# A two-block transformer kernel in float32: products of constants in PE's waits, narrow projections with the weights held, the scan's order, and two norms folded

**Trace summary.** The page is one execution under the profiler, slowest core; times in us unless marked ns, Lnnn a source line. Parts: engine busy times, 40 slices in busy tenths (PEclk is TensorE's granted clock), DMA queues, the critical chain, the costliest instruction groups (busy, mean ns, idle before and its releaser), DMA issues.

```text
span 3619.0 us, 41231 instructions
## 1 busy us (share of the span) xinstructions
PE 3482.1 (96%) x16578; PEld 2884.2 (80%) x16578; DVE 2155.5 (60%) x4286; ACT 599.0 (17%) x1256; POOL 11.1 (0%) x12
## 2 busy tenths in 40 slices
PE   7999999989999999999989999999899999999999
PEld 5888876768888888888668888867578865888887
DVE  6665748757665666555336545544246476677754
ACT  2000023231000010001231000023311134012110
POOL 0000000000000000000000000010000000000000
PEclk9999989989999999999999999999899999999999
DMA  6434412203434434332102222221122211222222
GB/s 247 150 125 148 160 61 86 73 36 109 150 126 148 154 134 146 113 118 86 51 30 76 93 82 88 88 83 66 55 70 90 75 64 47 90 73 93 82 88 76
DMA packets 62085, 355.68 MB, mean 98 GB/s; under 512 B 6292, under 2 KB 15124, under 8 KB 32276
## 3 DMA queue, kind: packets, MB, share of 16 engines
q1 hardware_dynamic: 61895, 353.05, 27.7%
HBM read 350.77 MB, written 9.34 MB: 100 GB/s over the span
## 4 chain that ended last, share of the span: by engine, by line
PE 89%; DVE 6%; issue 3%; ACT 1%; DMA 1%; DVEq 0%; SPq 0%; ACTq 0%
PE turn L415 39%; PE lin L415 30%; PE lin L362 6%; PE lin L453 4%; PE turn L362 1%; PE score L1414 1%; PE out L1397 1%; PE lin L450 1%; PE turn L1382 1%; PE out L415 1%; DVE normed_sums L544 1%; PE out L809 1%; PE turn L453 1%; PE score L600 1%; DVE work L795 0%
## 5 line engine op out<-in xcount | busy, mean ns | idle before, releaser
L415 PE MATMUL turn<-normed_sums,weight_ring 128*128 128x256 f32 x3880 | 912.9, 381 | 0.0
L415 PEld LDWEIGHTS turn<-normed_sums,weight_ring 128*128 128x128 f32 x3880 | 742.3, 191 | 102.4
L415 PE MATMUL lin<-normed_T,weight_ring 128*128 128x256 f32 x2176 | 511.0, 386 | 10.9 <-ACT normed_T L750 6.7
L415 PEld LDWEIGHTS lin<-normed_T,weight_ring 128*128 128x128 f32 x2176 | 416.3, 193 | 71.4 <-issue 13.8
L480 DVE TENSOR_TENSOR products<-products,lin 128x512 f32<-128x512 f32 x182 | 125.1, 687 | 527.8 <-PE lin L415 492.2
L415 PE MATMUL turn<-arena,weight_ring 128*128 128x256 f32 x1650 | 383.8, 383 | 0.0
L415 PE MATMUL lin<-arena,weight_ring 128*128 128x256 f32 x1576 | 360.5, 381 | 0.8 <-issue 0.8
L415 PEld LDWEIGHTS turn<-arena,weight_ring 128*128 128x128 f32 x1650 | 315.3, 192 | 43.0
L415 PEld LDWEIGHTS lin<-arena,weight_ring 128*128 128x128 f32 x1576 | 299.3, 191 | 42.3 <-issue 2.0
L415 PE MATMUL lin<-normed_sums,weight_ring 128*128 128x256 f32 x1312 | 323.2, 384 | 6.0 <-DVE normed_sums L544 6.0
L415 PEld LDWEIGHTS lin<-normed_sums,weight_ring 128*128 128x128 f32 x1312 | 250.9, 192 | 45.3 <-issue 7.2
(11 more groups left out here) (310 smaller groups left out, 3386.6 us busy)
## 6 DMA issues: line engine op xcount, KB each, us to landing
weight_ring<-in_up SPq DMA_DIRECT2D x110, 1024.0 KB, 4.8
arena<-in_ada SPq DMA_DIRECT2D x54, 768.0 KB, 4.4
weight_ring<-in_down SPq DMA_DIRECT2D x40, 1024.0 KB, 4.9
normed_T<-in_ada SPq DMA_DIRECT2D x36, 768.0 KB, 4.8
weight_ring<-in_down SPq DMA_DIRECT2D x20, 768.0 KB, 4.3
weight_ring<-in_dil_qk SPq DMA_DIRECT2D x9, 1024.0 KB, 4.8
weight_ring<-in_hyb_qk SPq DMA_DIRECT2D x8, 1024.0 KB, 4.8
weight_ring<-in_xbc SPq DMA_DIRECT2D x6, 1024.0 KB, 4.8
```

What stands on the lines that cost most here:

```text
L415: last = pe.matmul(o[:, n * H:(n + 1) * H], weight_block(slot, pairs, block, kp), op(kind, kp0 + kp), start=opens and n == 0 and kp == kps ...
```

**Old kernel.**

| | before |
|---|---|
| median of 3 runs | 3616.0 us (3602.89 to 3620.48) |
| profiled execution, its own time | 3620.8 us |
| profiled execution, span | 3619.0 us |
| mean granted TensorE clock | 0.973 |
| PE busy | 3482.1 us (96%) |
| DVE busy | 2155.5 us (60%) |
| ACT busy | 599.0 us (17%) |
| mean load of the 16 DMA engines' queue 1 | 27.7% |

**Task.**

```python
h = first_block(x, c, positions, ...)         # ends in _rmsnorm(h, final_g)
# second_block(h):
u = rmsnorm(x, ln1_g[i])
proj = u @ w_in[i]                            # q k v pool_in z xbc dt gates
y_a = dilated_attention_mixer(q, k, v, rel_bias) @ w_a[i]
y_b = pool_mixer(pool_in, pool_w[i], pool_scale[i]) @ w_b[i]
y_c = ssd_mixer(z, xbc, dt_raw, ...) @ w_c[i]
x = x + merged @ w_o[i]
# in ssd_mixer:
xbc = jax.nn.silu(causal_dwconv(xbc, conv_w, conv_b))   # xs | Bm | Cm
dt = jax.nn.softplus(dt_raw + dt_bias)                  # 16 heads: a narrow projection
cb = jnp.einsum("bclgn,bcsgn->bcgls", Cc, Bc)
states = jnp.einsum("bclgn,bgecl,bclgep->bcgepn", Bc, decay, xc)
```

**Modification.**

- `keep_busy` issues n products of the identity with 256 columns of constants, into a PSUM bank that is free at that moment. It is called in the prologue, behind the sums of squares and the spreading of each norm's tail, at the last pair of each attention, ahead of some waits, behind the scan's state products, and in the spreading between the networks.
- `project_few` makes the narrow projections (20 and 16 outputs) with the weights as the stationary operand and 512 tokens moving; `turn_few` transposes the result back. Before, the tokens were stationary in four tiles, and 20 or 16 columns moved.
- In the scan, the slabs of B and C come first, dt's chain starts behind the first slab, the last slab's products stand between, and the values are transposed by halves.
- `renorm` scales the residual once with both gains and both inverse roots in one operation; the residual's own scaling moves behind the first attention jobs (`scale_residual`).
- The first of the four tail sums moves ahead of the last product group; some condition-vector groups move by one place.

```diff
@@ -361,6 +362,11 @@
         def mm(pe, o, l, r, k, last):
             return pe.matmul(o, l, r, start=(k == 0), stop=(k == last))
 
+
+        def keep_busy(pe, bank, n, lo=H):
+            for _ in range(n):
+                pe.matmul(bank[:, lo:lo + H], C("ident"), cst[:, 0:H], start=True, stop=True, skip_group_check=True)
+
         def copy_job(s, c, dst, w=T, rows=P, **kw):
 
             o = bank_wait(s, c)
...
@@ -622,17 +628,23 @@
                 for h in range(2):
                     sum_half(pe, h, half(scaled_sums[:, 0, :], h), at=2)
 
+        def tail_sum_pe(pe, c, n, final=False):
+            m, h = TAIL[n]
+            per = 2 if final else 1
+            pe.wait_ge(tail_squares, c["tail"] + per * (n + 1))
+            if final:
+                sum_half(pe, h, tail_tile(tail_scaled, n), last=n >= 2, at=2)
+            ins = sum_half(pe, h, tail_tile(tail_sq, n), last=n >= 2)
+            if n >= 2:
+                ins.then_inc(sumsq_summed, 1)
+
         def tail_sums_pe(pe, c, final=False):
-            per = 2 if final else 1
-            for n, (m, h) in enumerate(TAIL):
-                pe.wait_ge(tail_squares, c["tail"] + per * (n + 1))
-                if final:
-                    sum_half(pe, h, tail_tile(tail_scaled, n), last=n >= 2, at=2)
-                ins = sum_half(pe, h, tail_tile(tail_sq, n), last=n >= 2)
-                if n >= 2:
-                    ins.then_inc(sumsq_summed, 1)
-            c.add("tail", 4 * per)
+            for n in range(1, 4):
+                tail_sum_pe(pe, c, n, final)
+            c.add("tail", 8 if final else 4)
             spread_pe(pe, c)
+            if not final:
+                keep_busy(pe, score[0], 3)
 
         def tail_act(s, c, final=False):
...
@@ -929,8 +941,11 @@
         def prologue_pe(pe, c):
             pe.wait_ge(const_loaded, 16)
             pe.wait_ge(cond_ready, 1)
+            keep_busy(pe, score[1], 4)
             pro_sums_pe(pe, 2)
+            keep_busy(pe, score[1], 6)
             pro_sums_pe(pe, 3)
+            keep_busy(pe, score[1], 7)
             pe.wait_ge(pro_taken, 1)
             pro_sums_pe(pe, 4)
             pe.wait_ge(onehot_loaded, 16)
...
@@ -1366,11 +1385,16 @@
             units = [u for pair in pairs for u in pair]
             return units, [(n, q) for n, u in enumerate(units) for q in range(len(u["parts"]))]
 
-        def attend_pe(pe, c, kind, pairs, fill, start=lambda p: None, values=None, outs=2):
+        def attend_pe(pe, c, kind, pairs, fill, start=lambda p: None, values=None, outs=2, busy=None):
 
             (units, order), pair0, head0 = in_order(pairs), c.n["pair"], c.n["head"]
             per = len(order) // len(pairs)
             for t in range(kind.steps(order)):
+                alone = busy is not None and t >= busy
+                if alone and t == busy:
+                    after(pe, lin_taken[1], c["bank1"])
+                if alone:
+                    keep_busy(pe, lin[1], 2, 0)
                 if 0 <= t - kind.lag < len(order):
                     at = t - kind.lag
                     n, q = order[at]
...
@@ -1386,6 +1410,8 @@
                     at = t - kind.lag - 1
                     n, q = order[at]
                     parts = units[n]["parts"]
+                    if alone:
+                        keep_busy(pe, lin[1], 1, 0)
                     pe.wait_ge(pT_ready, 2 * (pair0 + at + 1))
                     if at % per == 0:
                         after(pe, head_taken, head0 + outs * (at // per))
...
@@ -1540,6 +1566,23 @@
                     pe.wait_ge(u_ready, arriving + k + 1)
                 project_part(pe, c, w, rhs, k, **kw)
 
+
+        few = W[:, 8, :]
+
+        def project_few(pe, c, w, lhs, width):
+            o = bank_open(pe, c)
+            for k in range(len(lhs)):
+                last = mm(pe, o[0:width, :], w(k), lhs[k], k, len(lhs) - 1)
+            bank_close(c, last, note="few")
+
+        def turn_few(pe, c, width):
+            c.wait_mark(pe, "few")
+            o = bank_open(pe, c)
+            for b in range(QT):
+                last = pe.transpose(o[:, b * width:(b + 1) * width], few[0:width, b * P:(b + 1) * P],
+                                    C("ident", width, width=width))
+            bank_close(c, last)
+
         def project_rows_part(pe, c, w, lhs, tiles, width, k, **kw):
 
             o = bank_open(pe, c) if k == 0 else lin[bank_of(c)]
...
@@ -1751,10 +1794,11 @@
                 w = ring[:, slot, 0:SLAB].rearrange("p (k n) -> p k n", k=KT)
                 project(e, c, lambda k: w[:, k, 0:128], u_tiles, arriving=c.n["u"], note="iq0")
                 tiles_seen(c, "u")
-                project(e, c, lambda k: w[:, k, 128:256], u_tiles, note="iq1")
                 slot = take_slab(e, c)
                 ws = ring[:, slot, 0:KT * 20].rearrange("p (k n) -> p k n", k=KT)
-                project_rows(e, c, lambda k: ws[:, k, :], u_tiles, range(QT), 20)
+                project_few(e, c, lambda k: ws[:, k, :], u_tiles, 20)
+                project(e, c, lambda k: w[:, k, 128:256], u_tiles, note="iq1")
+                turn_few(e, c, 20)
                 rotate_pe(e, c, raw[0], "rot16", "iq0")
                 project(e, c, lambda k: w[:, k, 256:384], u_tiles, note="ik")
                 rotate_pe(e, c, raw[1], "rot16", "iq1")
...
@@ -1791,10 +1835,11 @@
                         c.add("foxrow")
                         e.wait_ge(foxrow_ready, c["foxrow"])
                     else:
+                        keep_busy(e, outp[1], 2)
                         c.add("rope", 2)
                         e.wait_ge(roped, c["rope"])
                 attend_pe(e, c, by_unit, [pair_units(p) for p in range(8)],
-                          in_pair(lambda p, t: fill_pe(e, c, p, t), 8), start, outs=1)
+                          in_pair(lambda p, t: fill_pe(e, c, p, t), 8), start, outs=1, busy=7 * STEPS)
 
                 c.banks(0, 1, 2, 3)
                 c.n["mixed"] = c["head"] - KT
...
@@ -2027,6 +2074,7 @@
                         group_sums_pe(e, c, 3, sums[:, 0, :])
                     elif name == "qr":
                         group_spread_pe(e, c)
+                        keep_busy(e, score[0], 4)
                         c.add("u", 3)
                         e.wait_ge(u_ready, c["u"])
                     for k in range(n):
...
@@ -2042,7 +2090,7 @@
                     c.add("rope")
                     e.wait_ge(roped, c["rope"])
                 attend_pe(e, c, by_unit, [mla_units(p) for p in range(4)],
-                          in_pair(lambda p, t: mla_step_pe(e, c, p + 1, t), 3), start, "v1")
+                          in_pair(lambda p, t: mla_step_pe(e, c, p + 1, t), 3), start, "v1", busy=3 * STEPS)
 
                 c.banks(0, 1, 2, 3)
                 c.n["mixed"] = c["head"] - KT
...
@@ -2122,6 +2170,15 @@
             return sp, pe, act, dve
 
 
+
+
+        both_g = gs[:, 0, :]
+
+        def scale_residual(v):
+            for k in range(KT):
+                v.scalar_tensor_tensor(out=hT[:, k, :], in0=hT[:, k, :], scalar=V("final_g", k, 1), in1=rinv, op0=ALU.mult,
+                                       op1=ALU.mult).then_inc(residual_scaled, 1)
+
         def renorm():
 
             def pe(e, c):
...
@@ -2147,14 +2205,16 @@
                 e.wait_ge(second_root, 1)
                 for h in range(2):
                     ins = e.reciprocal(second_roots[h], second_roots[h])
+                vlink(e, c, ins)
+                for h in range(2):
+                    ins = e.tensor_tensor(second_roots[h], second_roots[h], roots[h], ALU.mult)
                 ins.then_inc(second_ready, 1)
+                vlink(e, c, e.tensor_tensor(both_g, V("final_g"), V("ln1"), ALU.mult))
                 rinv_there(e, c)
                 e.wait_ge(second_spread, 1)
 
                 def scale_tile(k):
-                    vlink(e, c, e.scalar_tensor_tensor(out=hT[:, k, :], in0=hT[:, k, :], scalar=V("final_g", k, 1),
-                                                       in1=rinv, op0=ALU.mult, op1=ALU.mult))
-                    e.scalar_tensor_tensor(out=uT[:, k, :], in0=hT[:, k, :], scalar=V("ln1", k, 1), in1=second_rinv,
+                    e.scalar_tensor_tensor(out=uT[:, k, :], in0=hT[:, k, :], scalar=both_g[:, k:k + 1], in1=second_rinv,
                                            op0=ALU.mult, op1=ALU.mult).then_inc(u_ready, 1)
                 for kp in range(4):
                     scale_tile(2 * kp)
...
@@ -2293,7 +2354,7 @@
                     def fill(t):
                         for name, k, last in steps(p + 1, t):
                             dil_part_pe(e, c, p + 1, name, k, last)
-                    attend_pe(e, c, by_part, [dil_units(p)], fill, values="v")
+                    attend_pe(e, c, by_part, [dil_units(p)], fill, values="v", busy=0 if p == pairs - 1 else None)
                 c.banks(0, 1, 2, 3)
                 slab_pe(e, c, u_op)
                 slot = take_slab(e, c)
...
```

(150 more changed lines are left out.)

14 lines of the change are left out of this document (10 added, 4 removed).

**Effect.** New time over old: 0.9879, so faster.

| | before | after |
|---|---|---|
| median | 3616.3 us (4 runs, 3602.89 to 3620.48) | 3570.43 us (4 runs, 3569.9 to 3570.9) |
| ratio | | 0.9879, 95% interval 0.9854 to 0.9905 |
| span of the profiled execution | 3619.0 us | 3568.8 us |
| mean granted TensorE clock | 0.973 | 0.994 |

The account below looks back on a forecast made before the run. TensorE was taken to bound the kernel, losing time to idling and low clock. Gains of 12, 10, 10, 7 and 8 us make 47 us; less 5 us, the forecast was 3574 us, range 3545 to 3602 us.

Parts of the forecast that it names:

- Attention: Last pairs of the attentions: products of constants fill waits for VectorE; 12 us counted from two stretches' clock loss and idle time.
- Norms' tails: Behind the norms' tails: the change was counted to win 10 us.
- Narrow projections: Hybrid mixer's and scan's narrow projections: 512 columns an instruction take back 10 of 16 us of clock loss.
- The two norms in one product: Before the second block: halving the scaling chain gains 7 us, from 4.4 us idle and 5 us of clock loss.
- The scan's order: Scan stage: the new order gains 8 us, from 8 us idle and 3.6 us of clock loss.
- Products that outlast their wait: Products of constants that delay real work, and clock drops that stay: an estimated 5 us taken off the gain.
- The side that would have made the kernel slower: Products at low clock before ready work: some 80 cost 0.4 us each, ending at 3640 us; slower by over 0.5%: 0.05.

**Why the prediction was right, and which of its terms were not.**

The forecast was 3574 us, and 3570.4 us were measured. Its reading of the kernel holds: TensorE loses time by waiting and by running at 1.2 GHz after waits, and the change gets at both. The 46 us have no single source. With all products of constants removed from the changed kernel it took 3591.2 us, so they are worth 20.8 us, the largest part. With the scan stage put back it took 3580.9 us (10.4 us), and with the hybrid mixer's narrow projection and the two norms put back 3582.1 us (11.7 us). So the main cause stands on two legs: products of constants that keep TensorE at 2.4 GHz where it has real work next, and reordered work that takes away waits and a stretch at low clock.

The three numbers sum to 42.9 of the 46 us, but that is closer than the parts are known. In the profiled executions the changed kernel is 8.6 us ahead of the kernel before when the second norm's spread starts, and gains 41.6 us behind that point. There the three parts show 11.0, 8.6 and 10.9 us in their own stages, 30.5 us together. The other 11 us were not isolated: the first of the four tail sums, which moved ahead of the last product group, was not tried alone, and parts that each shift where the clock falls need not add up. Nor is the first part a firm gain. Two kernels whose TensorE work is the changed kernel's up to the second norm's spread reached it 3.3 and 5.1 us later than the changed kernel.

Point by point:

- **Attention, forecast 12 us: mis-sized.** The forecast took the low clock and the idle time of two stretches, 36 us together, and counted a third. Without these products the kernel took 3574.9 us, 4.5 us more, and that is not clear of the noise: its four times run from 3567.9 to 3576.1 us. The step in the last pair of the dilated attention lasts 8.99 us with them and 9.07 us without, because VectorE's chain sets it. The mean clock fell from 0.994 to 0.987 in that run, 25 us of the span, and 4.5 us were paid. Most of what was paid stands behind an attention and not in it: the first output product behind the hybrid mixer's took 2.08 us without them and 1.13 us with them.
- **Norms' tails, forecast 10 us: right.** Without the three products behind each tail the kernel took 3583.6 us, 13.2 us more, at a clock of 0.990. That is 14 us of clock for 13 us of time. About 4 of the 13 us may not be the tails': they stand in a stretch where a wait for a sum of the condition vectors was longer too (3.58 against 2.01 us).
- **Prologue, forecast nothing: open.** Without its 17 products the kernel took 3576.0 us, 5.6 us more. The forecast read clock losses from the recorded clock, and that stands at 1.00 there in the kernel before, whose matmuls yet took twice as long (four of 33x512 in 3.60 us against 1.89 us after). So there was something to gain that the forecast did not see. But in a trace of a kernel that keeps the 17 products the same four took 3.53 us, and its first norm's spread started at 40.4 us, as late as without them (40.5 us) and not at 35.4 us as in the changed kernel. How much of the 5.6 us these products earn stays open.
- **Narrow projections, forecast 10 us for both: right.** The hybrid mixer's gave 4.6 us by its stage in the trace. In the scan, the stage put back showed 10.19 us for 64 narrow instructions and 3.76 us for the eight products behind them, against 7.04 us and 1.99 us: 4.9 us. Together nearly 10 us.
- **The two norms in one product, forecast 7 us: right.** It gave 6.3 us by its stage.
- **The scan's order, forecast 8 us: mis-sized.** It took 3.5 us of waits away. The whole stage with its narrow projection gave 10.4 us by the median and 8.6 us by its stage, where the forecast's terms, 5 for the projection and 8 for the order, make 13 us.
- **Products that outlast their wait, minus 5 us: right in kind, its size not measured.** The first products behind the fourth norm start 3.04 us after the last spread instead of 2.12 us, because the products of constants ahead of them ran at 1.2 GHz and took 2.77 us. They cost less than they save there. In the dilated attention they cost more: it lasted 196.3 us with them and 195.2 us without.

So the sum came out near partly by luck. The attention was forecast 7.5 us too high and the scan's order 4.5 us too high. Against that stand 3 us more at the tails, a prologue that was not in the sum (up to 5.6 us), and the rest of the gain that no experiment accounts for. The side that would have made the kernel slower, products that do not hold the clock and stand before ready work, occurs in places, as behind the fourth norm, but does not prevail: the mean clock rose from 0.973 to 0.994. Its price was also worked out on too few products and does not come out: 80 at 0.4 us are 32 us, which from 3616 us gives 3648 and not 3640 us, and the changed kernel has 131 of them.

The Trainium skill's page "TensorE: Matmul & The Clock Gate" (Terms) prices the time at low clock as that time times the share of pulses left out. An estimate by that rule is 25 us for the fall from 0.994 to 0.987 in the attentions; the run without those products measured 4.5 us, and the measurement decides. At the norms' tails the rule and the run agree (14 and 13.2 us).

**What to carry to other kernels.**

Price a stretch at low TensorE clock by what ends each of its steps: at full value where TensorE is fed and nothing else holds it back, as behind the norms here, and near zero where another engine's chain sets the step, as in the last pair of an attention. Products of constants belong in the wait just ahead of dense work, the last one of an attention's last pair included; further inside a chain of another engine they brought little here, by stage 0.0 us in the first attention, 1.4 us in the second and a loss of 1.1 us in the dilated one. The two narrow products here were better made with the narrow side stationary and the wide side moving, with a transpose of the small result (4.6 and 4.9 us). And when kernels are compared by leaving parts out, lay their traces over each other as well: a part of a difference can stand in a stretch where the two kernels are the same.

**What the runs showed of the hardware.**

- TensorE starts at the lower rate, and the recorded clock does not say so. From 0 to 50 us the kernel before shows a granted clock of 1.00 in every window, while six matmuls of 128x1 take 1.41 us and four of 33x512 3.60 us. In the changed kernel, with products of constants ahead of them, the groups of six take 1.28, 0.72 and 0.80 us and the four 1.89 us, but the very first eight instructions of constants (128x256) take 3.78 us, twice what such eight take later (1.89 us). The mean clock of 0.973 therefore leaves this loss out. The Trainium skill, "TensorE: Matmul & The Clock Gate" (What's actually happening), says that "the default state is throttled, and activity releases the throttle"; the trace agrees, by these durations. The same page (Seeing it yourself) advises not to trust the trace's clock events fully; here too the trace agrees.
- The clock also fell while TensorE was never idle: in the narrow projection it was busy for all of the 5 us from 495 us in the kernel before, at a granted clock of 0.50. With the scan's narrow projection put back, its 64 instructions took 10.19 us.
- What products of constants bring at the start of an execution differs between profiled executions of kernels whose prologue is the same: the first norm's spread began at 35.4, 37.6, 39.4, 40.4 and 40.4 us in five of them, and at 40.5, 41.2 and 42.3 us in the three without such products. In the two last of the five the clock was mostly back at 1.2 GHz when the 33x512 matmuls came (3.05 and 3.53 us for four, granted clock 0.64 and 0.61 from 20 to 30 us, against 1.89 us and 0.85 in the changed kernel). What picks the time was not looked into.
